# Softmax attention: where ScalarE's exponential stands beside the rounding of the item four places back

## The chip, the core and the metric

The kernel runs on one core of one Trainium2 chip. The metric is the device time of one execution in microseconds (us): the median of several runs, and beside it the span of one profiled execution. TensorE (PE) multiplies and transposes into the banks of PSUM (`ps`), VectorE (DVE), ScalarE (ACT) and GpSimd (POOL) work on tiles, and SyncE (SP) starts transfers. Each engine has a program of its own, in an order that is fixed in the code; the engines meet only through semaphores.

## The reference, cut to what matters

Two blocks of two layers each run over 512 tokens of width 1024. Three times there is a softmax attention: the sparse attention of each layer of the first block (8 heads of 64) and the banded attention of the odd layer of the second block (16 heads of 64).

```python
s = jnp.einsum('bqhd,bkhd->bqhk', qb, k_sel) * (hd ** -0.5)      # sparse: 8 heads, two layers
s = jnp.where(valid[:, :, None, :], s, -jnp.inf)
p = jax.nn.softmax(s, axis=-1).astype(v.dtype)
return jnp.einsum('bqhk,bqkhd->bqhd', p, v_sel)
...
s = jnp.einsum('bqhd,bkhd->bhqk', q_c, k_b) + bias               # banded: 16 heads, one layer
prob = jax.nn.softmax(s, -1).astype(v.dtype)
return jnp.einsum('bhqk,bkhd->bqhd', prob, v_b)
```

The kernel computes both with one function over the keys up to the query's own tile and adds a bias that masks what is not visible. The rest (projections, retention, recurrences, experts, feed-forward) is not touched by the change.

## The kernel before, in words

`softmax_attention` (L1091) is called three times: twice as the stage "sparse_attention" and once as "band_attention". Its items are numbered n = 4h + t: head h and query tile t of 128 rows. An item of tile t has w = 128(t+1) key columns, so the widths run 128, 256, 384, 512 and start again with the next head. There are N = 32 items in a sparse stage and 64 in the band stage.

The way of one item n through the engines, with the names that the code and the rows use:

- **Scores** (PE, L1135 to L1139): three matmuls into a bank of PSUM. There are three such banks, and the bank is free again after the mask of item n-3.
- **Mask** (DVE, `mask`, L1218): scores times scale plus bias into the buffer `a` (two of them), and the row's maximum into a column. The rows show two instructions, the operation itself and the reading of its accumulator (DVE_READ_ACCUMULATOR2). Semaphore `masked`.
- **Exponential** (ACT, `exponentials`, L1275): exp of `a` into one of five tiles `p`, the row sum into a column; again two instructions (ACTIVATE, then ACTIVATION_READ_ACCUMULATOR). It waits for `masked` of item n and for `probs_turned` of item n-5, whose tile it takes over. Semaphore `exponentials`.
- **Row sum** (DVE, `row_sum`, L1223): the reciprocal of the sum.
- **Normalising** (POOL, L1191): `p` times the reciprocal. POOL also makes the low parts of keys, queries and values (L1174, L1178, L1184).
- **Turn** (PE, L1147): transposes of the t+1 blocks into one of three other banks. Semaphore `probs_turned`.
- **Rounding** (ACT, `probs_hi`, L1281): the high part of the turned probabilities, out of PSUM. It waits for `probs_turned`. Semaphore `probs_hi`.
- **Rest** (DVE, `probs_lo`, L1230): turned probabilities minus the high part. It waits for `probs_hi`. Semaphore `probs_lo`.
- Once a head: the product with the values (PE, L1158), the move of one half (ACT, L1267) and the sum of the halves (DVE, `head_sum`, L1235).

Every engine runs one loop over n, and the loops overlap several items. In iteration n, PE does the scores of n and the turn of n-4. DVE's order, which the change leaves alone, is

```python
for n in range(N + 8):
    if n < N:
        mask(n)
    if 1 <= n <= N:
        row_sum(n - 1)
    if n == 1:
        operands_lo(1)
    if 4 <= n <= N + 3:
        probs_lo(n - 4)
    if n >= 11 and n % ST == 3:
        head_sum(n // ST - 2)
```

ACT's loop holds, in iteration n, the rounding of item n-4, the exponential of item n, and now and then the rounding of keys or queries of a later head (L1256, L1261) and the move (L1267). In the band stage DVE also clears a corner of the bias once a head ahead of the mask of tile 0 (L1212), and SP fetches each head's bias.

Of the kernel before, what the change touches and what calls it, by code (L numbers as in the profile page):

```python
# [1090 lines left out]
def softmax_attention(K, name, heads, q, k, v_raw, v_parts, scale, bias, out, tiles, k_hi, more_p, bias_source=None):  # L1091
# [10 lines left out]
    N = len(items)  # L1102
# [151 lines left out]
    def s_(s):  # L1254
        def keys_hi(h):
            s.copy(k_hi(h // 2), k(h // 2)[0]).then_inc(qh.up(), 1)  # L1256

        def queries_hi(h):
            if h >= 2:
                s.wait_ge(sc.sem, sc.at(ST * (h - 1)))  # L1260
            s.copy(q_part(h, 0)[rows(h), :], q(h)).then_inc(qh.up(), 1)  # L1261

        def move(h):
            s.wait_ge(pv.sem, pv.at(h + 1))
            if h >= 2:
                s.wait_ge(oe.sem, oe.at(h - 1))
            s.copy(K.scr_q[rows(h), :], K.ps[others(h), 4 + h % 2, :]).then_inc(mo.up(), 1)  # L1267

        def exponentials(n):
            w = (items[n][1] + 1) * P  # L1270
            s.wait_ge(ma.sem, ma.at(n + 1))
            if n >= 5:

                s.wait_ge(tr.sem, tr.at(n - 4))
            s.activation(p(n)[:, 0:w], a(n)[:, 0:w], ACT.Exp, bias=col(n, 1), scale=-1.0, accum_out=col(n, 2)).then_inc(ex.up(), 1)  # L1275

        def probs_hi(n):
            h, t = items[n]
            w = (t + 1) * P
            s.wait_ge(tr.sem, tr.at(n + 1))  # L1280
            s.copy(pt(h, 0)[:, 0:t + 1, t * P:w], turned(n, w).rearrange("p (b q) -> p b q", q=P)).then_inc(ph.up(), 1)  # L1281

        keys_hi(0)
        queries_hi(0)
        for n in range(N + 7):
            if 4 <= n <= N + 3:
                probs_hi(n - 4)
            if n < N:
                exponentials(n)
                if n == 0:  # L1290
                    queries_hi(1)
                if n % ST == 1 and n // ST % 2 == 0 and n // ST + 2 < heads:
                    keys_hi(n // ST + 2)
                if n % ST == 3 and n // ST + 2 < heads:
                    queries_hi(n // ST + 2)
            if n < ST:
                s.copy(v_parts(None, n)[0], v_raw(n)).then_inc(vh.up(), 1)
            if n >= 10 and n % ST == 2:
                move(n // ST - 2)

    K.stage(name, sync=sync_, tensor=pe_, vector=v_, scalar=s_, gpsimd=g_)


# [2236 lines left out]
```

## Time and profile before

| | us |
|---|---|
| median of three runs | 3615.84 |
| the three runs | 3612.58, 3615.84, 3617.26 |
| span of the profiled execution | 3612.6 |

The profiled execution's own time is its span, 3612.6 us, which is also the shortest of the three runs; the page gives nothing around the span.

| engine | busy us | share of the span |
|---|---|---|
| PE, matmuls | 3241.7 | 90% |
| DVE | 2241.4 | 62% |
| ACT | 1312.3 | 36% |
| POOL | 639.1 | 18% |

These shares are means over stages with different limits: most of the span is PE's in the projections, and the three attention stages, from about 323 to 385, from 1149 to 1211 and from 3012 to 3122 us, are short stretches in which the shares are others.

### The profile page before, as it was taken

Reading aid. Unit: us, or ns where it says so; the run is one execution under the profiler, and the core shown is the slowest. Engines: PE = TensorE matmul, PEld = TensorE weight load, DVE = VectorE, ACT = ScalarE, POOL = GpSimd, SP = SyncE. Lnnn points to the kernel's source line nnn. Section 1 sums busy time; section 2 is a strip of 40 time slices with the busy share of each in tenths; the row PEclk is TensorE's granted clock in tenths of the full one; section 3 lists DMA queues with packets and bytes.
Section 4 is the critical chain, followed back from the end, with each engine's and each line's share of the span. In section 5 each row is a group of like instructions: output and inputs, shape, how many; then the busy total and the mean of one; then the engine's idle time right before and its main releaser. Section 6 shows DMA issues by size and latency. Waiting matters only on the chain. (4 is left out here: it accounts for less than half of the span.)

```text
span 3612.6 us, 46297 instructions
## 1 busy us (share of the span) xinstructions
PE 3241.7 (90%) x18394; PEld 2611.5 (72%) x18394; DVE 2241.4 (62%) x3600; ACT 1312.3 (36%) x1869; POOL 639.1 (18%) x612
## 2 busy tenths in 40 slices
PE   8997789997997888998996888889999998899998
PEld 7874577886883667886763776767787797777787
DVE  7978657995768747996646775553533425644424
ACT  2234535773133624774312112132222326532222
POOL 0126420001016511001601232111000104311000
PEclk9997789999996888999998987989999999999999
DMA  7720006992620004992220000022222221122222
GB/s 272 268 103 1 2 17 240 375 362 77 239 104 0 1 21 173 372 373 94 94 88 12 2 2 1 2 83 80 88 95 92 83 96 38 44 97 90 86 99 76
DMA packets 59591, 401.40 MB, mean 111 GB/s; under 512 B 6768, under 2 KB 8432, under 8 KB 12272
## 3 DMA queue, kind: packets, MB, share of 16 engines
q1 hardware_dynamic: 53616, 356.49, 27.0%
q0 software_dynamic: 5760, 41.95, 3.1%
q8 instruction: 146, 2.39, 0.3%
q14 instruction: 69, 0.57, 0.0%
HBM read 396.31 MB, written 2.10 MB: 110 GB/s over the span
## 5 line engine op out<-in xcount | busy, mean ns | idle before, releaser
L141 PE MATMUL ps<-t_part,weight_hi 128*128 128x512 f32 x2152 | 864.3, 402 | 64.8 <-DVE scr_part L186 33.3
L143 PE MATMUL ps<-t_part,ring_lo 128*128 128x512 f32 x2152 | 849.5, 395 | 0.0
L142 PE MATMUL ps<-scr_part,weight_hi 128*128 128x512 f32 x1640 | 648.8, 396 | 0.0
L141 PEld LDWEIGHTS ps<-t_part,weight_hi 128*128 128x128 f32 x2152 | 413.1, 192 | 159.3 <-DVE ring_lo L173 64.6
L351 DVE TENSOR_TENSOR ring_lo<-ring,weight_hi 128x2048 fp32r<-128x2048 f32 x133 | 314.4, 2364 | 342.2 <-ACT weight_hi L344 342.2
L344 ACT CAST weight_hi<-ring 128x2048 fp32r<-128x2048 f32 x133 | 253.8, 1908 | 669.7 <-PE ps L143 669.7
L143 PEld LDWEIGHTS ps<-t_part,ring_lo 128*128 128x128 f32 x2152 | 411.3, 191 | 88.0
L142 PEld LDWEIGHTS ps<-scr_part,weight_hi 128*128 128x128 f32 x1640 | 315.5, 192 | 70.3 <-issue 5.4
L142 PE MATMUL ps<-big_part,weight_hi 128*128 128x512 f32 x512 | 201.1, 393 | 0.0
L3225 DVE SCALAR_TENSOR_TENSOR big<-ps,rstd 128x512 f32<-128x512 f32 x64 | 44.2, 690 | 164.9 <-PE ps L143 164.7
L207 POOL TENSOR_TENSOR big<-big 128x512 f32<-128x512 f32 x28 | 48.0, 1715 | 524.2 <-ACT big L200 520.7
L455 DVE SCALAR_TENSOR_TENSOR big<-t,c_act,big 128x256 f32<-128x256 f32 x252 | 123.3, 489 | 9.0
L799 POOL TENSOR_TENSOR h<-x 128x512 f32<-128x512 f32 x4 | 9.1, 2280 | 646.2 <-DVE x L2251 646.2
L1191 POOL TENSOR_TENSOR t<-t,cols 128x128 f32<-128x128 f32 (+1 forms) x103 | 72.5, 719 | 227.6 <-DVE cols L1223 225.5
L142 PEld LDWEIGHTS ps<-big_part,weight_hi 128*128 128x128 f32 x512 | 97.5, 190 | 20.5
L141 PE MATMUL ps<-weight_hi,t_part 128*128 128x256 f32 x384 | 111.0, 289 | 0.0
L142 PE MATMUL ps<-ring_lo,t_part 128*128 128x256 f32 x384 | 109.8, 286 | 0.0
L143 PE MATMUL ps<-weight_hi,scr_part 128*128 128x256 f32 x384 | 109.7, 286 | 0.0
L2163 DVE TENSOR_TENSOR t_part<-t,weight_hi 128x2048 fp32r<-128x2048 f32 x42 | 95.9, 2283 | 0.7 <-ACT weight_hi L2138 0.7
L2163 DVE TENSOR_TENSOR ring_lo<-ring,weight_hi 128x2048 fp32r<-128x2048 f32 x42 | 95.7, 2283 | 0.0
L2093 PE MATMUL ps<-weight_hi,big_part 128*128 128x512 f32 x232 | 93.0, 401 | 0.0
L2373 ACT COPY big<-ps 128x512 f32<-128x512 f32 x24 | 14.1, 587 | 216.4 <-PE ps L143 216.4
(657 smaller groups left out, 6964.7 us busy)
## 6 DMA issues: line engine op xcount, KB each, us to landing
ring<-in_w_moe SPq DMA_DIRECT2D x84, 1024.0 KB, 5.0
t<-in_w_moe SPq DMA_DIRECT2D x84, 1024.0 KB, 5.0
ring<-in_w SPq DMA_DIRECT2D x64, 1024.0 KB, 4.9
t<-in_w_ada POOLq DMA_DIRECT2D x40, 1024.0 KB, 6.4
ring<-in_w_in SPq DMA_DIRECT2D x32, 1024.0 KB, 5.9
ring<-in_even_in SPq DMA_DIRECT2D x15, 1024.0 KB, 4.9
ring<-in_qkv SPq DMA_DIRECT2D x12, 1024.0 KB, 4.9
ring<-in_w_out SPq DMA_DIRECT2D x8, 1024.0 KB, 4.9
```

What stands on the lines that cost most here:

```text
L141: pe.matmul(bank, w_hi, x_hi, start=first, stop=False)
L142: pe.matmul(bank, w_hi, x_lo, start=False, stop=False)
L143: return pe.matmul(bank, w_lo, x_hi, start=False, stop=last)
L207: g.tensor_tensor(self.spare(0), self.spare(0), self.spare(c), ALU.add).then_inc(self.added.up(), 1)
L344: s.copy(K.w_hi[:, n % 2, :], K.ring[:, g % NSLOT, :]).then_inc(w_hi.up(), 1)
L351: v.tensor_tensor(K.ring_lo[:, g % NSLOT, :], K.ring[:, g % NSLOT, :], K.w_hi[:, n % 2, :].bitcast(F32), ALU.subtract).then_inc(w_lo.up(), 1)
L455: ins = v.scalar_tensor_tensor(out=part, in0=w[:, k, :], scalar=K.c_act[:, k:k + 1], in1=part, op0=ALU.mult, op1=ALU.add)
L1191: g.tensor_tensor(p(n)[:, 0:w], p(n)[:, 0:w], col(n, 3).to_broadcast([P, w]), ALU.mult).then_inc(no.up(), 1)
L2093: pe.matmul(products(n), h_hi, hi[:, kk, :], start=(k == 0), stop=False)
L2163: v.tensor_tensor(moe.slot(s)[1], moe.slot(s)[0], moe.hi(s).bitcast(F32), ALU.subtract).then_inc(w_lo.up(), 1)
L2373: return s.copy(big(2 * j + i), ps)
L3225: v.scalar_tensor_tensor(out=o, in0=ps, scalar=0.0, in1=K.rstd[:, :], op0=ALU.max, op1=ALU.mult).then_inc(st.up(), 1)
```

## The change

The loop of ACT in `softmax_attention` calls `exponentials(n)` ahead of `probs_hi(n - 4)` and no longer behind it. No instruction is added or removed, and no wait is written differently.

```diff
         for n in range(N + 7):
+            if n < N:
+                exponentials(n)
             if 4 <= n <= N + 3:
                 probs_hi(n - 4)
             if n < N:
-                exponentials(n)
                 if n == 0:
                     queries_hi(1)
```

On ScalarE, in the first sparse stage, iterations 16 to 19 (head 4) stood as follows before; in the brackets are the semaphores that the instruction waits for, L1281 is the rounding and L1275 the exponential.

```order
L1281 CAST scr_rounded<-ps 128x128 [waits probs_turned]
L1275 ACTIVATE t_51,cols<-t_51,cols 128x128 [waits probs_turned,masked]
L1281 CAST scr_rounded<-ps 128x2x128 [waits probs_turned]
L1275 ACTIVATE t_51,cols<-t_51,cols 128x256 [waits probs_turned,masked]
L1256 CAST rstd_rounded<-big 128x512
L1281 CAST scr_rounded<-ps 128x3x128 [waits probs_turned]
L1275 ACTIVATE t_52,cols<-t_51,cols 128x384 [waits probs_turned,masked]
L1267 COPY scr_q<-ps 64x512 [waits head_summed,head_product]
L1281 CAST scr_rounded<-ps 128x4x128 [waits probs_turned]
L1275 ACTIVATE t_52,cols<-t_51,cols 128x512 [waits probs_turned,masked]
```

The same iterations on ScalarE in the changed kernel:

```order
L1275 ACTIVATE t_51,cols<-t_51,cols 128x128 [waits probs_turned,masked]
L1281 CAST scr_rounded<-ps 128x128 [waits probs_turned]
L1275 ACTIVATE t_51,cols<-t_51,cols 128x256 [waits probs_turned,masked]
L1281 CAST scr_rounded<-ps 128x2x128 [waits probs_turned]
L1256 CAST rstd_rounded<-big 128x512
L1275 ACTIVATE t_52,cols<-t_51,cols 128x384 [waits probs_turned,masked]
L1281 CAST scr_rounded<-ps 128x3x128 [waits probs_turned]
L1267 COPY scr_q<-ps 64x512 [waits head_summed,head_product]
L1275 ACTIVATE t_52,cols<-t_51,cols 128x512 [waits probs_turned,masked]
L1281 CAST scr_rounded<-ps 128x4x128 [waits probs_turned]
```

In each iteration the two have changed places, and what stood behind the exponential (L1256, L1267) now stands behind the rounding. The same holds for iterations 4 to N-1 of all three stages.

On VectorE these rows stand in the same iterations, in both kernels alike: L1218 is the mask with the reading of its accumulator, L1223 the row sum, L1230 the rest.

```order
L1218 ISA t_51,cols<-ps,t_51 128x128 [waits exponentials,score_product]
L1218 ISA cols 128x1
L1223 RECIPROCAL cols<-cols 128x1 [waits exponentials]
L1230 TENSOR_TENSOR scr_rounded<-ps,scr_rounded 128x128 [waits probs_hi]
L1218 ISA t_51,cols<-ps,t_51 128x256 [waits exponentials,score_product]
L1218 ISA cols 128x1
L1223 RECIPROCAL cols<-cols 128x1 [waits exponentials]
L1230 TENSOR_TENSOR scr_rounded<-ps,scr_rounded 128x2x128 [waits probs_hi]
```

Nothing moved here; the rest L1230 stands, as before, between the mask of its own iteration and that of the next.

## Rows read from the trace of the kernel before

**Rows 1.** Windows: four heads of each sparse stage, twelve of the band; busy us, count, granted clock

```profile
347.81:370.12 22.31, 19.74 (x122) 16.35 (x121) 18.28 (x69) 20.01 (x57) 17.93 (x22) 1.00 0.00 1
1173.71:1196.04 22.33, 19.74 (x122) 16.36 (x121) 18.29 (x69) 20.02 (x57) 17.91 (x22) 1.00 0.01 1
3041.10:3109.62 68.52, 60.24 (x362) 49.54 (x361) 56.09 (x217) 61.53 (x172) 55.36 (x66) 1.00 0.15 44
```

**Rows 2.** Timeline, ACT, one head: start us, us, line, operation, [idle before <- releaser]

```profile
353.90 0.40 ACT L1275 ACTIVATE t<-t,cols 128x128 f32<-128x128 f32 x1 [0.17 <-DVE cols L1218]
...
354.30 0.35 ACT L1281 CAST scr_rounded<-ps 128x256 fp32r<-128x256 f32 x1
354.55 0.51 ACT L1275 ACTIVATE t<-t,cols 128x256 f32<-128x256 f32 x1
...
355.06 0.60 ACT L1256 CAST rstd_rounded<-big 128x512 fp32r<-128x512 f32 x1
355.57 0.47 ACT L1281 CAST scr_rounded<-ps 128x384 fp32r<-128x384 f32 x1
...
357.28 0.59 ACT L1281 CAST scr_rounded<-ps 128x512 fp32r<-128x512 f32 x1
357.76 0.72 ACT L1275 ACTIVATE t<-t,cols 128x512 f32<-128x512 f32 x1
...
358.48 0.61 ACT L1261 CAST big_part<-big 64x512 fp32r<-64x512 f32 x1
```

**Rows 3.** Timeline, DVE, the same head

```profile
352.11 0.69 DVE L1230 TENSOR_TENSOR scr_rounded<-ps,scr_rounded 128x512 fp32r<-128x512 f32 x1 [0.58 <-ACT scr_rounded L1281]
...
353.78 0.08 DVE L1218 DVE_READ_ACCUMULATOR2_ANT cols<- 128x1 f32 x1
...
353.85 0.27 DVE L1230 TENSOR_TENSOR scr_rounded<-ps,scr_rounded 128x128 fp32r<-128x128 f32 x1
...
354.38 0.08 DVE L1218 DVE_READ_ACCUMULATOR2_ANT cols<- 128x1 f32 x1
...
354.68 0.42 DVE L1230 TENSOR_TENSOR scr_rounded<-ps,scr_rounded 128x256 fp32r<-128x256 f32 x1
...
355.49 0.08 DVE L1218 DVE_READ_ACCUMULATOR2_ANT cols<- 128x1 f32 x1
...
356.07 0.56 DVE L1230 TENSOR_TENSOR scr_rounded<-ps,scr_rounded 128x384 fp32r<-128x384 f32 x1 [0.42 <-ACT scr_rounded L1281]
...
357.15 0.08 DVE L1218 DVE_READ_ACCUMULATOR2_ANT cols<- 128x1 f32 x1
...
357.90 0.69 DVE L1230 TENSOR_TENSOR scr_rounded<-ps,scr_rounded 128x512 fp32r<-128x512 f32 x1 [0.59 <-ACT scr_rounded L1281]
...
359.31 0.07 DVE L1218 DVE_READ_ACCUMULATOR2_ANT cols<- 128x1 f32 x1
```

**Rows 4.** Timeline, all engines: rest of 128 columns right behind its rounding

```profile
340.38 0.27 ACT L1281 CAST scr_rounded<-ps 128x128 fp32r<-128x128 f32 x1 [0.36 <-PE ps L1147]
...
340.68 0.29 DVE L1230 TENSOR_TENSOR scr_rounded<-ps,scr_rounded 128x128 fp32r<-128x128 f32 x1 [0.41 <-ACT scr_rounded L1281]
```

**Rows 5.** Timeline, DVE, band stage: from the rest of 512 columns to the next head's mask

```profile
3051.18 0.69 DVE L1230 TENSOR_TENSOR scr_rounded<-ps,scr_rounded 128x512 fp32r<-128x512 f32 x1 [0.59 <-ACT scr_rounded L1281]
...
3052.78 0.08 DVE L1218 DVE_READ_ACCUMULATOR2_ANT cols<- 128x1 f32 x1
```

**Rows 6.** Windows: heads 1 and 2 of each stage, columns as in Rows 1

```profile
331.75:347.81 16.06, 11.26 (x56) 9.41 (x55) 8.71 (x35) 12.10 (x34) 14.36 (x16) 0.76 0.00 1
1157.55:1173.71 16.16, 11.48 (x56) 9.52 (x55) 8.70 (x35) 12.09 (x34) 14.35 (x16) 0.76 0.00 0
3021.10:3041.10 20.00, 12.18 (x57) 9.95 (x58) 9.01 (x35) 12.99 (x34) 18.30 (x17) 0.66 0.12 35
```

**Rows 7.** Source view of L1281: what ended the idle time before it (us, times)

```profile
  PE ps L1147: 22.9, 28
```

**Rows 8.** Timeline, PE: value products of a head, band's first, a sparse stage's last two

```profile
3034.17 2.27 PE L1158 MATMUL ps<-scr_rounded,big_part 128*128 128x512 f32 x8
...
375.17 1.48 PE L1158 MATMUL ps<-scr_rounded,h_rounded 128*128 128x512 f32 x8 [1.45 <-DVE scr_rounded L1230]
...
379.51 1.92 PE L1158 MATMUL ps<-scr_rounded,h_rounded 128*128 128x512 f32 x8 [1.64 <-DVE scr_rounded L1230]
```

## The prediction

> **What bounds the kernel now.** The page's shares say little here: PE is busy for 90% of the whole span, but the change touches three stages that make up some 230 us of it. So I read the timeline of each stage first, marked where the mask of each head's first tile starts, and asked the windows between those marks. The reader is to see that a head takes 22.31/4 = 5.58 us in a sparse stage (22.33/4 in the second) and 68.52/12 = 5.71 us in the band, and that ACT is the busiest engine there, 20.01 of 22.31 and 61.53 of 68.52 us, 90% both times, with POOL, DVE and PE at 80 to 88% [rows 1]. ACT's timeline shows the same: its instructions stand nearly end to end, with a wait of 0.17 us for a mask [rows 2]. These stretches are ACT's.
>
> The other view is DVE's timeline beside it. DVE waits once or twice a head, 0.42 and 0.59 us, for ACT's rounding ahead of the rest L1230 [rows 3]. These waits cost little, because DVE has room. They do show how the two engines are tied: mask n on DVE releases exponential n on ACT, rounding releases rest, and the rest stands ahead of the next mask on DVE.
>
> How tightly they are tied is a matter of order. Before, ACT does rounding n-4 and then exponential n. The rest n-4 can therefore run while ACT is still in exponential n, and mask n+1 follows it under that same cover. Go round the loop: mask n, exponential n, rounding n-3 (behind it on ACT), rest n-3, mask n+2. One turn of the loop carries **two** items.
>
> **The change, part by part.** Nothing is added or removed, so every instruction keeps its duration and only waits move. ACT now does exponential n and then rounding n-4. DVE's order is untouched: mask n, row sum n-1, rest n-4, mask n+1. Now rest n-4 waits for rounding n-4, which stands behind exponential n, which waits for mask n. The loop is mask n, exponential n, rounding n-4, rest n-4, mask n+1: one turn carries **one** item, and DVE and ACT take turns and never overlap on it. Behind the waiting exponential on ACT stands the rounding, whose input has long been ready; behind the waiting rest on DVE stand the head sum and the next mask, and through the mask the scores of item n+3 and the next exponential.
>
> The price of a turn, from start to start of the rows, so that an instruction's overlap with the next is counted once:
>
> - DVE, from the start of the rest to the start of the reading of the next mask's accumulator: 353.85 to 354.38, 354.68 to 355.49, 356.07 to 357.15, and 357.90 to 359.31, the last with the head sum in it: 0.53 + 0.81 + 1.08 + 1.41 = 3.83 us a head. The head before took 352.11 to 353.78 = 1.67 for the last one; the two kinds alternate, so I add half of 0.26: 3.96 [rows 3].
> - From that reading to the start of the waiting exponential: 353.78 to 353.90, 0.12, where ACT did wait for DVE [rows 2, 3]. Four times: 0.48.
> - ACT, from the start of the exponential to what follows: 0.40 (353.90 to 354.30), 0.51 (354.55 to 355.06), 0.72 (357.76 to 358.48), and for 384 columns, halfway, 0.61 [rows 2]: 2.24.
> - From the start of the rounding to the start of the rest that waits for it: 0.30 for 128 columns [rows 4], 0.50 for 384 (355.57 to 356.07), 0.62 for 512 (357.28 to 357.90) [rows 2, 3], and halfway 0.40 for 256: 1.82.
>
> Together 3.96 + 0.48 + 2.24 + 1.82 = 8.50 us a head. Before, the same loop gave 8.50/2 = 4.25 us a head, below ACT's 5.58, which is why it did not show. In the band the step into the next head is 3051.18 to 3052.78 = 1.60 where a sparse stage has 1.41, for the clearing of the bias corner [rows 5]: 8.69.
>
> What lies beside the loop and so costs nothing: ACT's other casts and the move, 0.51 to 0.61 us each. They now stand behind the rounding, while DVE does rest and mask; the shortest such cover, from rounding 256 to the next exponential, is 0.40 + 0.81 + 0.12 = 1.33 us against 0.25 + 0.51. If that cover were gone each would cost its 0.5 us, about 1.3 us a head. The row sum runs under the exponential. POOL, with 17.93/4 = 4.5 us of work a head [rows 1], is further from being the limit than before, and each turn (PE) has more time to arrive. SP's bias transfers are let go by the masks, a whole head ahead, and come later along with them.
>
> The sum over heads. Items 0 to 3 of a stage have no rounding and do not change. Heads 3 to 7 of a sparse stage go from 5.58 to 8.50: 5 x 2.92 = 14.6 us, two stages 29.2. Heads 3 to 15 of the band go from 5.71 to 8.69: 13 x 2.98 = 38.7. Heads 1 and 2 are another matter: they take 16.06, 16.16 and 20.00 us now, with POOL busy for 14.36, 14.35 and 18.30 of it [rows 6], because it makes the low parts of the values there. If the longer loop hides under POOL's work, a pair costs 17.0 - 16.1 = 0.9 us in a sparse stage and nothing in the band, 1.8 in all; if it comes on top, 2 x 2.9 in each, 17.4 in all. POOL is busy for 89 to 92% of them, so I stay near the hidden end: 1.8 a stage, 5.4. The tail of each stage, where only roundings are left, keeps its order.
>
> 29.2 + 38.7 + 5.4 = 73.3 us. The profiled execution would go from 3612.6 to 3685.9. The median of the runs is 3.2 us above it, and I put the forecast there: 3615.8 + 73.3 = **3689 us**, 2.0% slower.
>
> One premise is that ACT keeps its order. In the trace it does: while it waited 0.17 us for the mask at 353.90, the rounding that stood next in its order did not pass [rows 2]; that row alone cannot show that the rounding's input was there already. The Trainium skill (TensorE: Matmul & The Clock Gate, in the section on the array's architectural detail) calls the queues of ScalarE and VectorE strictly first in, first out; by that the change takes full effect.
>
> **The rivals.**
>
> *PE's clock falls.* PE's busy share in the steady heads goes from 19.74/22.31 = 88% [rows 1] to 4.94/8.50 = 58%. In heads 1 and 2 it is 61 to 71% with a granted clock of 0.66 to 0.76 [rows 6], so stretches at half clock, 1.2 GHz, may come. A head's value product then takes 2.27 instead of 1.48 us [rows 8]. If all of PE's 4.94 us grew so, they would be 7.6, still under 8.50, so PE does not become the bound. In the tail its last product and turn are on the path: the product 1.92 (at a clock partly fallen) to 2.27 and as much again for the turn and the product before, about 1.3 us a stage. Time: 3689 + 4 = 3693. The Trainium skill (TensorE: Matmul & The Clock Gate, Part 1: The HAM clock gate) says the full clock is given for activity and taken back in idleness, which speaks for this rival; rows of the steady heads, all at 1.00, do not decide it.
>
> *On the other side: the exponential gains by not standing behind a late turn.* ACT waited 22.9 us in 28 places for PE's turn ahead of the rounding [rows 7]. If the exponential ran in that time and nothing else closed the loop, up to that much would come back: 3615.8 - 22.9 = 3593. It decides only where the rest does not hold up the next mask; in DVE's order it always does. And a good part of those waits lies in heads 1 and 2, where POOL is the limit.
>
> *The change does nothing*, because ACT passes over a waiting exponential and rounds first: 3616.
>
> *Some of the turn overlaps after all*, say the 0.12 us steps and half of the steps from rounding to rest: 0.48 + 0.91 = 1.4 us a head off for the 23 steady heads: 32 us less, 3657.
>
> **How the numbers follow.** The forecast 0.60; the clock 0.25; partial overlap 0.11; nothing 0.02; the gain 0.02. Only the last is faster, and all but the last two are slower by more than 0.2% (7 us, about what a measurement of this kernel can tell from no change): faster 0.02, same 0.02, slower 0.96. The range takes in the two ends of heads 1 and 2 (3685 to 3701), the clock on top, and an error of a tenth of a microsecond in each of a head's four turns (23 x 0.4 = 9 us either way): 3672 to 3706.
>
> **What would show each step.** In steady heads, a period of 8.5 us (sparse) and 8.7 (band); ACT busy near 60% with a wait for L1218 ahead of every exponential; DVE waiting for L1281 ahead of every rest, about a microsecond or more; the first two heads hardly longer. I am wrong if ACT's rounding appears ahead of its exponential, if DVE's mask starts before the rest in front of it, or if something unseen (PE at half clock) ends these waits in place of ACT and DVE.

## The result and the profile after

The changed kernel takes 3698.82 us, the median of four runs (3694.85 to 3701.39), beside 3614.72 us for the kernel before (four runs, 3612.58 to 3617.26). The ratio is 1.0232, with an interval of 1.0217 to 1.0246: 84 us slower. The profiled execution's span went from 3612.6 to 3697.3 us, 84.7 more. The forecast was 3689, in a range of 3672 to 3706.

The head of the page of the changed kernel, with each engine's busy time and share:

```profile
span 3697.3 us, 46297 instructions
...
PE 3280.8 (89%) x18394; PEld 2645.3 (72%) x18394; DVE 2242.4 (61%) x3600; ACT 1314.7 (36%) x1869; POOL 640.4 (17%) x612
```

DVE, ACT and POOL work as long as before, to within 2.4 us; only PE is busy 39 us longer, with the same number of matmuls. So nothing was added: the time is waiting, and a part of the matmuls ran at a lower clock. The page cannot say where. The windows of the changed kernel can, cut at the masks of the first tiles as in [rows 1, 6]: four heads of each sparse stage and twelve of the band, then heads 1 and 2, then each stage's last head with its tail (columns as in [rows 1], the granted clock third from the end).

```profile
350.09:384.50 34.41, 23.79 (x121) 20.07 (x120) 18.41 (x69) 20.27 (x56) 17.86 (x21) 0.83 0.00 1
1195.51:1229.57 34.06, 22.58 (x122) 19.25 (x121) 18.32 (x70) 20.27 (x56) 17.85 (x21) 0.90 0.00 1
3083.17:3188.33 105.16, 72.17 (x361) 60.97 (x360) 57.10 (x217) 62.86 (x172) 55.95 (x65) 0.82 0.09 28
...
331.21:350.09 18.88, 12.97 (x56) 10.69 (x55) 8.57 (x35) 12.07 (x33) 14.73 (x16) 0.71 0.00 0
1177.50:1195.51 18.01, 11.79 (x56) 9.34 (x55) 8.57 (x35) 12.07 (x33) 14.71 (x16) 0.78 0.00 0
3061.46:3083.17 21.71, 12.41 (x57) 10.02 (x58) 8.88 (x36) 12.90 (x33) 18.41 (x17) 0.68 0.11 31
...
384.50:400.78 16.28, 11.21 (x47) 9.57 (x46) 8.07 (x25) 7.10 (x19) 3.92 (x5) 0.71 0.00 0
1229.57:1247.14 17.57, 11.89 (x47) 10.13 (x45) 7.97 (x25) 7.10 (x19) 3.92 (x5) 0.60 0.00 0
3188.33:3206.09 17.76, 12.27 (x47) 10.43 (x45) 8.08 (x24) 7.11 (x19) 3.92 (x5) 0.60 0.00 0
```

The last three answer to these windows of the kernel before:

```profile
370.12:382.76 12.64, 8.00 (x47) 6.45 (x45) 8.01 (x25) 6.87 (x18) 3.88 (x5) 0.90 0.00 0
...
1196.04:1208.67 12.63, 7.98 (x47) 6.43 (x45) 8.02 (x25) 6.87 (x18) 3.88 (x5) 0.91 0.00 0
3109.62:3121.68 12.06, 7.41 (x46) 5.95 (x44) 7.95 (x24) 6.87 (x18) 3.88 (x5) 0.98 0.00 1
```

The reader is to see that ACT does the same 20.27 us of work in four heads, now 59% of 34.41 us and not 90%: no engine is near its limit, and that is what a loop of waits looks like. The differences are 12.10 + 11.73 + 36.64 = 60.5 us for the steady heads, 2.82 + 1.85 + 1.71 = 6.4 for heads 1 and 2, and 3.64 + 4.94 + 5.70 = 14.3 for last heads and tails. That is 81.2 of the 84.7 us.

The other 3.5 us have no place. Outside the three stages the two traces run side by side with an offset that wanders up and down: the first mask of the second sparse stage stands at 1153.15 before and 1173.09 after, 19.94 apart, where the first stage had left 18.02, while a matmul between them (L143) stands at 883.05 and 905.50, 22.45 apart. The runs of the kernel before spread over 4.7 us, and in the traces of all the kernels of this document the time outside the three stages (a stage counted from its first mask to its last head sum) lies between 3390.8 and 3406.1 us (3395.7 before, 3399.2 after). So I count these 3.5 as spread between executions.

How one turn of the loop goes shows best in the timeline. First ACT of the changed kernel, head 4 (columns as in [rows 2]):

```profile
358.98 0.40 ACT L1275 ACTIVATE t<-t,cols 128x128 f32<-128x128 f32 x1 [1.18 <-DVE cols L1218]
...
359.38 0.24 ACT L1281 CAST scr_rounded<-ps 128x128 fp32r<-128x128 f32 x1
360.32 0.51 ACT L1275 ACTIVATE t<-t,cols 128x256 f32<-128x256 f32 x1 [0.70 <-DVE cols L1218]
...
360.83 0.35 ACT L1281 CAST scr_rounded<-ps 128x256 fp32r<-128x256 f32 x1
...
362.15 0.62 ACT L1275 ACTIVATE t<-t,cols 128x384 f32<-128x384 f32 x1 [0.45 <-DVE cols L1218]
...
362.76 0.46 ACT L1281 CAST scr_rounded<-ps 128x384 fp32r<-128x384 f32 x1
...
364.45 0.72 ACT L1275 ACTIVATE t<-t,cols 128x512 f32<-128x512 f32 x1 [0.62 <-DVE cols L1218]
...
365.29 0.59 ACT L1281 CAST scr_rounded<-ps 128x512 fp32r<-128x512 f32 x1
```

DVE in the same head:

```profile
358.86 0.08 DVE L1218 DVE_READ_ACCUMULATOR2_ANT cols<- 128x1 f32 x1
...
359.66 0.29 DVE L1230 TENSOR_TENSOR scr_rounded<-ps,scr_rounded 128x128 fp32r<-128x128 f32 x1 [0.64 <-ACT scr_rounded L1281]
...
360.21 0.08 DVE L1218 DVE_READ_ACCUMULATOR2_ANT cols<- 128x1 f32 x1
...
361.22 0.42 DVE L1230 TENSOR_TENSOR scr_rounded<-ps,scr_rounded 128x256 fp32r<-128x256 f32 x1 [0.85 <-ACT scr_rounded L1281]
...
362.03 0.08 DVE L1218 DVE_READ_ACCUMULATOR2_ANT cols<- 128x1 f32 x1
...
363.25 0.56 DVE L1230 TENSOR_TENSOR scr_rounded<-ps,scr_rounded 128x384 fp32r<-128x384 f32 x1 [1.06 <-ACT scr_rounded L1281]
...
364.33 0.08 DVE L1218 DVE_READ_ACCUMULATOR2_ANT cols<- 128x1 f32 x1
...
365.91 0.69 DVE L1230 TENSOR_TENSOR scr_rounded<-ps,scr_rounded 128x512 fp32r<-128x512 f32 x1 [1.42 <-ACT scr_rounded L1281]
...
367.32 0.07 DVE L1218 DVE_READ_ACCUMULATOR2_ANT cols<- 128x1 f32 x1
```

Read the two fences against each other: reading of the accumulator 358.86, exponential 358.98, rounding 359.38, rest 359.66, next reading 360.21, next exponential 360.32. Apart from ACT's other casts, which run during DVE's part, each engine stands idle while the other works, in every one of the four turns; in [rows 2, 3] they overlapped. How often this happens is told by the source views of the changed kernel: for each line, what ended the idle time of its engine, with us and times. For the exponential, L1275:

```profile
  DVE cols L1218: 105.4, 116
```

For the rounding, L1281, the same, and below it who waited for it:

```profile
  PE ps L1147: 10.4, 3
...
  DVE scr_rounded L1230: 124.1, 122
```

The change turns 116 items, iterations 4 to 31 in two stages and 4 to 63 in the third, 28 + 28 + 60. That the exponential waits 116 times as well is a coincidence: three of the waits are those of item 0 of each stage, 2.1 us each and there before the change too, and 113 are of turned items; item 4 of each stage, the first to be turned, finds its mask done. Before, this wait came to 14.4 us in 26 of these rows, the three of item 0 among them.

### The profile page after: what moved, and what is told of

The parts are those of the page before. It is cut to its first block and busy times, and to the rows that moved or that the text cites. A ratio compares the mean times of both kernels' runs of the same rounds, so it can differ in the third digit from the quotient of the medians.

```text
span 3697.3 us, 46297 instructions
## 1 busy us (share of the span) xinstructions
PE 3280.8 (89%) x18394; PEld 2645.3 (72%) x18394; DVE 2242.4 (61%) x3600; ACT 1314.7 (36%) x1869; POOL 640.4 (17%) x612
## 5 line engine op out<-in xcount | busy, mean ns | idle before, releaser
L143 PE MATMUL ps<-t_part,ring_lo 128*128 128x512 f32 x2152 | 849.8, 395 | 0.0
L143 PEld LDWEIGHTS ps<-t_part,ring_lo 128*128 128x128 f32 x2152 | 411.5, 191 | 88.1
L1230 DVE TENSOR_TENSOR scr_rounded<-ps,scr_rounded 128x128 fp32r<-128x128 f32 (+3 forms) x128 | 62.6, 491 | 124.2 <-ACT scr_rounded L1281 124.1
L143 PE MATMUL ps<-weight_hi,scr_part 128*128 128x256 f32 x384 | 109.7, 286 | 0.0
```

Of the source, the lines that this page charges most:

```text
L143: return pe.matmul(bank, w_lo, x_hi, start=False, stop=last)
L1230: v.tensor_tensor(pt(h, 1)[:, blocks, t * P:w], turned(n, w).rearrange("p (b q) -> p b q", q=P), pt(h, 0)[:, blocks, t * P:w].bitcast(F32) ...
```

## The experiments

Where a difference to the kernel before is given, it is to the median of its runs taken beside the experiment: 3615.01, 3613.61 or 3616.34 us.

**Moving the rest out of the loop.** Each iteration's rest is taken one item later in DVE's order, so that it follows the next mask. The loop should then carry two items again. (The ring of columns for maxima and sums is made twice as long, since it is read later.)

```diff
-            if 4 <= n <= N + 3:
-                probs_lo(n - 4)
+            if 5 <= n <= N + 4:
+                probs_lo(n - 5)
```

> The changed kernel, with DVE's rest one iteration later (rest n-5 behind mask n in place of rest n-4), and 32 columns in place of 16 for the row statistics, so that nothing is overwritten early. Theory of the loop: rest n-5 no longer waits for exponential n, one turn of the loop carries two items again, and ACT is the bound as before: a steady head falls from 8.6 to between 5.4 and 6.4 us (the upper end because the value product now waits for a rest that comes later), in all 3605 to 3640 us. Rival, the exponential ahead of the rounding is itself what costs (or TensorE's clock): DVE's order does not matter and the time stays near 3699 us.

Measured: 3652.27 us (3647.92 to 3652.91), ratio 1.0097 (1.008 to 1.0114). More than half of the loss is gone, but not all; the time is 12 us above the upper end of what was expected. What took its place shows in this kernel's timeline of DVE:

```profile
365.16 0.56 DVE L1218 CUSTOM_DVE_ANT_0 t<-ps,t 128x384 f32<-128x384 f32 x1 [2.37 <-PE ps L1139]
```

and in its timeline of PE, just ahead of that:

```profile
362.18 1.87 PE L1158 MATMUL ps<-scr_rounded,h_rounded 128*128 128x512 f32 x8 [1.56 <-DVE scr_rounded L1230]
363.85 0.63 PE L1135 MATMUL ps<-t_part,big_part 128*128 128x384 f32 x1
```

A head's value product waits for the last rest of the head. On PE it stands ahead of the scores of tile 2, which now come late, and the mask waits 2.37 us for them. Heads of this first sparse stage alternate between about 6.1 and 8.0 us (masks of tile 0 at 346.66, 354.67, 360.72, 368.87, 374.91). The expectation had named the product's wait, but had not followed it on to the scores behind the product.

TensorE's clock has a part in this, too. Here are the long head of these rows and the head of the same place in the second sparse stage, in the columns of [rows 1]:

```profile
360.72:368.87 8.15, 6.28 (x30) 5.40 (x30) 4.59 (x18) 5.48 (x16) 5.11 (x6) 0.79 0.01 2
...
1195.78:1202.38 6.60, 4.72 (x30) 4.00 (x30) 4.60 (x18) 4.96 (x16) 5.12 (x6) 1.00 0.01 4
```

In the second stage the clock stays at 1.00, and four heads take 25.95 us and not 28.25. So what is left of the loss is about 0.9 us a head at the full clock (6.49 against 5.58) and about 1.5 where the clock falls, with the product and the scores behind it at the longer times of the rows above.

**Moving the product with it.** The same, and the value product, the move of its half and the sum of the halves each one iteration later.

```diff
-            if n >= 9 and n % ST == 1:
+            if n >= 10 and n % ST == 2:
                 head(n // ST - 2)
...
-            if n >= 10 and n % ST == 2:
+            if n >= 11 and n % ST == 3:
                 move(n // ST - 2)
...
-            if n >= 11 and n % ST == 3:
-                head_sum(n // ST - 2)
+            if n >= 12 and n % ST == 0:
+                head_sum(n // ST - 3)
```

> As the run with the rest one iteration later, and the value product, the move and the head sum one iteration later as well, so that the product finds its last rest done. Theory of the loop: ACT-bound heads of 5.3 to 5.7 us, and as the exponential no longer stands behind a late turn, part of the 22.9 us that ACT waited for turns before can come back: 3600 to 3618 us. Rival, the exponential ahead is itself what costs: near 3699 us. If the product's place did not matter in the run before, both give the same time within 4 us.

Measured: 3610.92 us (3608.45 to 3618.05, ten runs), ratio 0.999 (0.9981 to 1.0). All 84 us are gone while ACT still does the exponential first. Four heads of this kernel, in the windows' columns:

```profile
345.04:367.45 22.41, 18.53 (x121) 15.62 (x120) 18.27 (x70) 19.93 (x58) 18.96 (x23) 1.00 0.01 1
```

5.60 us a head with ACT busy for 89%: ACT bounds again, at the full clock. So nearly all of the cost comes from the place of the exponential together with the place of the rest; what the exponential's place costs by itself is left to the last pair of experiments.

**Part of the change alone.** If every turned iteration costs its own share, halves of the change cost their parts. Once the exponential goes first in the band only, once in the iterations of 512 columns only.

```diff
-            if n < N:
+            if n < N and heads == 16:
                 exponentials(n)
             if 4 <= n <= N + 3:
                 probs_hi(n - 4)
             if n < N:
+                if not (heads == 16):
+                    exponentials(n)
```

The second has `n % ST == 3` in place of `heads == 16`.

> The exponential ahead of the rounding in the band stage alone, both sparse stages as before. If the stages add up, the band's own 44 us remain and the sparse stages' 37 us with the 3.6 us behind them go: 3657 to 3662 us. A cause outside the loop (the program as a whole being laid out differently) would not split by stage.

> The exponential ahead of the rounding in the iterations of tile 3 alone (512 columns), in all three stages; in the other three of four iterations the order of before. Read from the timeline of before: the exponential of 512 columns would start where its rounding did, the rounding and the rest 0.72 us later, and with them the head sum and the next mask. If each iteration with the order turned costs its own share of the 2.9 us a head, this one costs 0.7, in 29 heads about 20 us, and the time is 3630 to 3642 us. If the loss needs the closed loop of all four, it is under 8 us; if the wide item carries most of it, over 40.

Measured: 3662.02 us (3659.51 to 3667.1) for the band alone, 47 us over the kernel before and at the upper end of what was expected. The stages add up, as its windows show, four heads of the first sparse stage and twelve of the band:

```profile
349.27:371.61 22.34, 19.75 (x122) 16.39 (x121) 18.28 (x70) 20.02 (x57) 17.92 (x22) 1.00 0.00 1
...
3051.18:3156.33 105.15, 72.13 (x361) 60.97 (x360) 57.07 (x217) 62.85 (x172) 56.04 (x65) 0.82 0.10 28
```

The sparse heads take what they took before (22.31), the band's what they take in the changed kernel (105.16). For the widest items alone 3639.82 us (3634.14 to 3641.17) were measured, as expected: some 26 us for a quarter of the iterations.

**Doubling what lies in the loop.** The rest is done twice, with the same result, in the changed order and, as a control, in the order before.

```diff
             v.tensor_tensor(pt(h, 1)[:, blocks, t * P:w], turned(n, w).rearrange("p (b q) -> p b q", q=P),
+                            pt(h, 0)[:, blocks, t * P:w].bitcast(F32), ALU.subtract).then_inc(st.up(), 1)
+            v.wait_ge(st.sem, st.n)
+            v.tensor_tensor(pt(h, 1)[:, blocks, t * P:w], turned(n, w).rearrange("p (b q) -> p b q", q=P),
                             pt(h, 0)[:, blocks, t * P:w].bitcast(F32), ALU.subtract).then_inc(pl_.up(), 1)
```

> The changed kernel with every rest on DVE done twice, the second writing the same values again: 0.3, 0.4, 0.55 and 0.7 us more DVE work per item, 2.0 us a head. Theory of the loop: DVE's work is on the path all the time, so the whole 2.0 us comes on top in some 27 heads' worth of items, 50 to 62 us: 3749 to 3761 us. Rival (ACT or PE sets the pace, DVE waits have room): DVE's waits of 0.6 to 1.4 us ahead of the rests would take up the added work, and the time stays within 15 us of 3699.

> The kernel before with every rest on DVE done twice, as the control for the run on the changed kernel. DVE has 4.6 of 5.6 us a head before, so with 2.0 us more it becomes the bound at about 6.6 us and only 1.0 us a head shows, some 20 to 32 us: 3635 to 3647 us, about half of what the same work costs in the changed kernel. If DVE were on the path before as well, the two would cost the same.

Measured, two runs each: 3756.38 us in the changed order, 57.6 over the changed kernel, and 3652.88 in the order before, 39 over the kernel before and 6 above what was expected. One window of each tells more than the totals. Rest twice, order changed:

```profile
354.44:396.89 42.45, 29.61 (x121) 25.32 (x121) 26.19 (x86) 20.26 (x56) 17.83 (x21) 0.66 0.00 1
```

Rest twice, order before:

```profile
348.83:375.25 26.42, 19.74 (x122) 16.38 (x121) 25.05 (x86) 20.56 (x56) 17.97 (x22) 1.00 0.00 1
```

In the order before a head takes 6.6 us and DVE is busy for 95% of it: DVE is simply full, and the head is as long as DVE's work. In the changed order a head takes 10.6 us, 2.1 more than without the second rest, with DVE busy for only 62%. Work on DVE is paid in full there although DVE has room.

**PE's clock.** Three kernels give PE matmuls whose result nobody uses, to see whether the lower clock costs time. First two of 512 columns ahead of each item's scores, then one of 256, and then two of 512 only once a head, in the gap in which PE waits for the rest ahead of the value product:

```diff
-            pe.wait_ge(pl_.sem, pl_.at(ST * (h + 1)))
             if h >= 2:
                 pe.wait_ge(oe.sem, oe.at(h - 1))
+            for _ in range(2):
+                pe.matmul(K.ps[:, 4 + h % 2, :], K.mean_d[:, :], K.tri[:, 2:6, :], start=True, stop=True)
+            pe.wait_ge(pl_.sem, pl_.at(ST * (h + 1)))
```

> The changed kernel with two matmuls of 512 columns more ahead of the scores of each item from item 4 on, into the bank that the scores then overwrite: 1.8 us more work for PE in a head at full clock. If part of the loss is TensorE's clock (the tails longer by 5.5 us than the loop gives, 3.6 us behind the stages, some 0.2 us a head where the product came late), the granted clock in steady heads returns from 0.83 to about 1.00 and the time falls by 5 to 12 us, to 3687 to 3694. If the clock does not matter, the time stays at 3699 or rises with the added work. Either way a steady head stays at 8.5 to 8.7 us, if the loop of DVE and ACT sets it.

> The changed kernel with one more matmul of 256 columns ahead of the scores of each item from item 4 on, a quarter of the work added in the first run of this kind, where two of 512 columns took 1.9 us an item and PE became the bound: now some 0.46 us an item, 1.8 us a head, PE near 6.8 of 8.5 us. If the clock is worth what the two traces suggest (tails 5.5 us, behind the stages 3.6, late products about 1 to 3), the granted clock in steady heads goes to about 1.00 and the time to 3685 to 3694. If the clock does not matter, 3699 or more. The steady head stays at 8.5 to 8.7 us.

> The changed kernel with two matmuls of 512 columns more ahead of each head's value product, into the bank that the product then overwrites, put where PE waits 2.3 us for the last rest, so that they delay nothing at full clock (about 1.3 us) and little at half (1.7). If the clock's part of the loss is real, the granted clock in steady heads goes from 0.83 to 0.95 or more, in the tails from 0.60 to 0.71 to above 0.85, and the time falls by 4 to 10 us, to 3688 to 3694. If the clock costs nothing, the time stays within 2 us of 3698.

Measured: 3761.08 us (3752.06 to 3763.83), 3698.28 (3696.12 to 3699.16) and 3695.48 (3689.76 to 3697.34, five runs; ratio 1.0211, 1.0198 to 1.0224). All three lie above the times that were expected if the clock matters. The first answers nothing: its two matmuls stand as 1.88 us of PE for each item, four times what I had put, and PE became the bound at 11 us a head. The second answers little: the filler itself stands ahead of the scores, and with the clock at 0.92 to 0.95 the steady heads took 34.41, 34.78 and 105.36 us, no less than without it. The third does more, and its windows, of one profiled execution, say what, steady heads and tails in turn:

```profile
349.90:383.93 34.03, 26.94 (x138) 18.95 (x137) 18.31 (x70) 20.26 (x56) 17.87 (x21) 1.00 0.00 1
383.93:399.95 16.02, 12.41 (x55) 8.31 (x53) 7.98 (x25) 7.10 (x19) 3.92 (x5) 0.89 0.00 1
1196.37:1230.41 34.04, 26.93 (x138) 18.95 (x137) 18.32 (x69) 20.25 (x56) 17.88 (x21) 1.00 0.00 1
1230.41:1246.43 16.02, 12.42 (x55) 8.30 (x53) 7.97 (x25) 7.10 (x19) 3.92 (x5) 0.89 0.00 1
3084.16:3188.70 104.54, 85.08 (x410) 59.33 (x409) 56.74 (x217) 62.81 (x172) 55.99 (x65) 0.95 0.10 28
3188.70:3204.68 15.98, 12.16 (x54) 8.18 (x52) 7.99 (x24) 7.10 (x19) 3.92 (x5) 0.89 0.01 2
```

With the clock back at 1.00 and 0.95 the steady heads take 34.03, 34.04 and 104.54 us, 1.0 less in all than in the changed kernel; the tails, at 0.89 in place of 0.71 and 0.60, take 0.26, 1.55 and 1.78 less, 3.6. Heads 1 and 2 take 19.55, 19.59 and 23.48 us in the same view, 4.0 more, where the filler comes on top at a clock of 0.71 to 0.80. So the total moves by little, 3.3 us, less than the intervals of the two ratios can tell apart; the clock's price is in the windows, not in the total.

**Does the exponential ahead gain anything?** The rest and the product stand late in both of these; ACT's order is that of after in the first and that of before in the second.

```diff
-            if n < N:
-                exponentials(n)
             if 4 <= n <= N + 3:
                 probs_hi(n - 4)
             if n < N:
+                exponentials(n)
```

> The run with the rest and the value product one iteration later once more, in more rounds, to tell its 4 us from no change: 3606 to 3614 us if the gain is real, 3614 or more if not.

> The kernel before, with the same later rest, product, move and head sum, but the rounding ahead of the exponential as it was. If the gain of the run beside it comes from exponentials that no longer stand behind a late turn, this one has none of it: 3612 to 3622 us, and at least 3 us above the other. If it comes from the later product, the two are within 2 us.

Measured: 3612.82 us (3606.83 to 3621.66, twelve runs) and 3612.18 (3603.62 to 3616.57, eleven), ratios 0.9991 (0.9982 to 0.9999) and 0.9983 (0.9974 to 0.9992). The totals show no difference between them, and both are some 4 us, 0.1 to 0.2%, below the kernel before. The windows do show one. Four heads of the second, with the rounding first:

```profile
344.89:366.08 21.19, 18.91 (x121) 15.77 (x120) 17.74 (x69) 20.13 (x58) 18.85 (x23) 1.00 0.01 2
```

That is 5.30 us a head, against 5.60 with the exponential first (the window of the same kernel above), and the three stages together take 208.8 us against 216.2 (216.9 in the kernel before). In these two executions the time outside the stages differs the other way, 3406.1 against 3392.8 us; why the totals come out alike stays open. The source views fit the longer stages: the exponential ahead trades one wait for another and a longer one. The rounding waits for the turn for 10.0 us and not 22.7, and the exponential for the mask for 30.6 us and not 8.6, 9.3 us more in sum.

## Why the prediction was right

**One turn carries one item: right, and shown.** The changed order was kept while the rest was moved, and the 84 us went; half of the change cost about half; a second rest was paid in full. The sum of the turn was 8.50 us in a sparse stage and 8.69 in the band. In the filled kernel, where the clock holds, heads take 34.03/4 = 8.51 and 104.54/12 = 8.71 us. Term by term in head 4, from 358.86 to 367.32, the fences above give 0.55 + 0.81 + 1.08 + 1.41 = 3.85 for DVE (3.96 forecast as a mean over two kinds of head, of which this is the shorter), 0.12 + 0.11 + 0.12 + 0.12 = 0.47 to the exponential (0.48), 0.40 + 0.51 + 0.61 + 0.84 = 2.36 for ACT (2.24) and 0.28 + 0.39 + 0.49 + 0.62 = 1.78 from rounding to rest (1.82): 8.46. The head ahead of it, of the other kind, has 4.11, 0.46, 2.26 and 1.74 us from 350.29 to 358.86: 8.57. That the mean comes so near to 8.50 is in part luck. The step from the exponential of 512 columns to the rounding is 0.84 us in one kind of head and 0.72 in the other, which the forecast took for both; this put ACT's part some 0.06 us too low in the mean, and the steps from rounding to rest were put as much too high. Rows of before priced the loop because no instruction changed, only what they waited for.

**ACT keeps its order: right.** In all 116 turned items the rounding stands behind its exponential, and 113 of these exponentials wait. In 89 of the 113 the turn that the rounding needs had ended before the wait began. One of them is in head 4, on PE:

```profile
362.22 0.84 PE L1147 MATMUL ps<-ident,t 128*128 128x128 f32 x4
```

This turn ended at 363.06; ACT waited from 363.83 to 364.45 for a mask, and the rounding of that turn did not pass. The Trainium skill's first in, first out for ScalarE (TensorE: Matmul & The Clock Gate, the section on the array's architectural detail) agrees with these rows.

**What hides costs nothing: right.** ACT's other casts and the move ran under DVE's part of the turn (in head 4 L1256 at 361.08 and L1267 at 363.25); the exponential behind them still waits 0.45 and 0.62 us for its mask in the ACT rows above.

**Heads 1 and 2: nearly right.** 5.4 forecast, 6.4 measured, near the end at which the loop hides under POOL's work.

**The gain from late turns: the waits went, the gain did not come.** ACT's waits for the turn fell from 22.9 us in 28 places [rows 7] to 10.4 in 3, one in each tail. With the loop open there was still nothing to win: in the last pair of experiments the exponential ahead makes a head longer by 0.3 us.

**The clock: the step that was mis-sized.** Forecast and measurement differ by 9.8 us, in the spans by 84.7 - 73.3 = 11.4. Steady heads make 1.4 of this (60.5 against 8 x 2.92 + 12 x 2.98 = 59.1), heads 1 and 2 make 1.0, the tails 14.3 - 8.8 = 5.5, and 3.5 lie outside the stages. The 1.6 us between 9.8 and 11.4 are the step from the span to the median, put at 3.2 and measured at 1.5. I had given the clock a chance of one in four, as a rival at 3693 with "PE does not become the bound", and kept it out of the forecast. As a sum of PE's work that is right, as an order it is not. Here are four heads of the changed kernel one by one:

```profile
350.09:358.64 8.55, 5.15 (x33) 4.25 (x32) 4.66 (x18) 5.06 (x14) 4.17 (x5) 1.00 0.00 0
358.64:367.12 8.48, 6.07 (x30) 5.18 (x29) 4.51 (x18) 5.59 (x15) 5.38 (x6) 0.74 0.01 3
367.12:376.04 8.92, 7.69 (x33) 6.67 (x33) 4.75 (x19) 5.05 (x14) 4.15 (x5) 0.67 0.00 0
376.04:384.50 8.46, 4.87 (x30) 3.97 (x29) 4.49 (x17) 4.56 (x13) 4.16 (x5) 0.92 0.00 0
```

In the third PE is busy for 7.69 us, as the rival put it (7.6), and the head still gets 0.4 us longer. PE's timeline of the changed kernel there, with the same product in the next head:

```profile
366.65 2.60 PE L1158 MATMUL ps<-scr_rounded,h_rounded 128*128 128x512 f32 x8 [2.29 <-DVE scr_rounded L1230]
369.06 0.63 PE L1135 MATMUL ps<-t_part,big_part 128*128 128x384 f32 x1
...
375.33 1.50 PE L1158 MATMUL ps<-scr_rounded,h_rounded 128*128 128x512 f32 x8 [1.23 <-DVE scr_rounded L1230]
```

and DVE's, where the mask of tile 2 waits for those scores:

```profile
370.36 0.56 DVE L1218 CUSTOM_DVE_ANT_0 t<-ps,t 128x384 f32<-128x384 f32 x1 [0.27 <-PE ps L1139]
```

PE idles 2.29 us for the rest, runs the product at half clock in 2.60 us in place of 1.50, and the scores behind it are late for the mask. "Each turn has more time" held for the turn, not for the scores. In the tail the last product and turn are on the path, as the rival said, and the loss was larger there: 0.7 to 2.7 us, where it had put 1.3 a stage. That figure does not come out of its rows, where 2.27 - 1.92 = 0.35 taken three times is about 1.1, and the price of the product was low as well: the row of 2.27 us stood at a granted clock of 0.59, while the one of 2.60 above stood at 0.50. The filled kernel, whose fillers only add work to PE, gave 1.0 of the 1.4 and 3.6 of the 5.5 back when the clock rose (one profiled execution of each kernel), and a tail of the second filled kernel at the same 0.89 took 15.64 us. So for these 4.6 us the clock is shown. The other 1.9 in the tails, and the 1.0 in heads 1 and 2, stay open.

## What to carry to other kernels

When two engines release each other, count how many items one turn of the loop carries, and compare the turn's length per item with the busiest engine: swapping two instructions on one engine can halve the count while every busy time stays as it was. Add the turn from start to start of rows in the profile of before; that priced it here to a few hundredths of a microsecond. To undo such a loop, move the partner on the other engine, and then follow what waits for that partner too: here the rest alone gave back half, and the rest with the value product all of it in the total. Even then the order with the rounding first had the shorter heads, 5.30 us against 5.60.

## What the runs showed of the hardware

- TensorE's clock fell in heads that were all alike in their work: 1.00, 0.74, 0.67 and 0.92 in four successive ones. The values between 0.5 and 1 are mixtures of two levels: the product of 2.60 us in these heads stood at a granted clock of 0.50, the one of 1.50 us at 1.00. The Trainium skill (TensorE: Matmul & The Clock Gate, Part 1: The HAM clock gate) gives these two levels, 1.2 and 2.4 GHz, in its table of the states. PE had no idle time longer than 2.29 us in the stretch (345 to 384.5 us).
- A lower clock can be free: the head at 0.74 took 8.48 us, the next one of the same kind, at 0.92, 8.46. Where rows show what it cost, a late product pushed the scores behind it (8.92 us at 0.67 against 8.55 at 1.00, and with the rest alone moved 28.25 against 25.95 in four heads), or it fell in a tail.
- A filler of two matmuls of 512 columns with both operands in full float32 stands in the trace as four rows, 1.88 us together, where I had put 0.45.
